# Starting the last three threshold searches closer together, with four sets of search state

## What was changed

Pairs 4, 5 and 6 start in rounds 44, 49 and 55 in place of 44, 55 and 66, so that up to four pairs are in flight, and the state of a search is kept in four sets. The rounds go from 98 to 87. The indexer work of a pair is spread over the rounds between the start of the pair before it and its own, and the attention of pairs 0 to 5 over rounds 33 to 44, 44 to 55, 55 to 66, 66 to 77, 77 to 82 and 82 to 87; that of pair 6 follows the last round, as before. The weight load is issued in round 67, which was round 77. A slot, the unit by which picks and output scaling are delayed, is now a bit that is there; before it was one of three places in a round, filled or not.

```diff
+        NB = 4
...
-            t = S.take([128, NF, 2], dt)
-            return [t[:, i, :] for i in range(NF)]
+            t = S.take([128, NB, 2], dt)
+            return [t[:, i, :] for i in range(NB)]
...
-        STAG = 11
+        START = (0, 11, 22, 33, 44, 49, 55)
...
-        for w in range(NP + NF - 1):
-            back = []
-            if w + 1 < NP:
-                back += idx_pieces(w + 1)
-            if w == 0:
-                back += attn_pieces([0, 1])
-            if 0 <= w - NF < NP:
-                back += attn_pieces(sorted(pair[w - NF]))
-            rounds = STAG if w < NP + NF - 2 else 32 - STAG * (NF - 1)
-            nslot = rounds * NF
-            if w == NP:
+        tasks = [(START[k - 1], START[k], idx_pieces(k)) for k in range(1, NP)]
+        tasks.append((0, 11, attn_pieces([0, 1])))
+        ATTN = (33, 44, 55, 66, 77, 82, 87)
+        for k in range(NP - 1):
+            assert ATTN[k] >= START[k] + 33
+            tasks.append((ATTN[k], ATTN[k + 1], attn_pieces(sorted(pair[k]))))
+        done = [0] * len(tasks)
+        for r in range(START[NP - 1] + 32):
+            live = [k for k in range(NP) if 0 <= r - START[k] < 32]
+            if r == START[NF] + 34:
                 order.append(("load",))
...
+            for t, k in enumerate(live):
+                i = r - START[k]
+                order.append(("bit", k, 31 - i))
+                if i == 31:
+                    order += [("post", k, 0), ("post", k, 1), ("sg", k, 0), ("sg", k, 1)]
+                    late += [(slots + 2, ("pick", k, 0)), (slots + 3, ("pick", k, 1))]
                 slots += 1
                 put_late(slots)
-                want = len(back) * (t + 1) // nslot
-                for p in back[done:want]:
-                    put(p)
-                done = want
+                for m, (r0, r1, todo) in enumerate(tasks):
+                    if r0 <= r < r1:
+                        want = len(todo) * ((r - r0) * len(live) + t + 1) // ((r1 - r0) * len(live))
+                        for p in todo[done[m]:want]:
+                            put(p)
+                        done[m] = want
+        put_late(slots + 4)
...
-                    b = k % NF
+                    b = k % NB
```

More of the change, by code:

```diff
@@ L927, in per_flight @@
         def per_flight(dt):
-            t = S.take([128, NF, 2], dt)
-            return [t[:, i, :] for i in range(NF)]
+            t = S.take([128, NB, 2], dt)
+            return [t[:, i, :] for i in range(NB)]
         cnt, sgn, gtd = [per_flight(F32) for _ in range(3)]
         cand, candx, drop, Ti, di = [per_flight(I32) for _ in range(5)]
-        UPI = [S.take([128, 2, 31], I32) for _ in range(NF)]
-        DNF = [S.take([128, 2, 31], F32) for _ in range(NF)]
+        UPI = [S.take([128, 2, 31], I32) for _ in range(NB)]
+        DNF = [S.take([128, 2, 31], F32) for _ in range(NB)]
         nn = per_flight(F32)
@@ L1014, in put_late @@
                     late.remove(item)
-        for w in range(NP + NF - 1):
-            back = []
-            if w + 1 < NP:
-                back += idx_pieces(w + 1)
-            if w == 0:
-                back += attn_pieces([0, 1])
-            if 0 <= w - NF < NP:
-                back += attn_pieces(sorted(pair[w - NF]))
-            rounds = STAG if w < NP + NF - 2 else 32 - STAG * (NF - 1)
-            nslot = rounds * NF
-            if w == NP:
-                order.append(("load",))
[L1027 to L1035, removed]
+        tasks = [(START[k - 1], START[k], idx_pieces(k)) for k in range(1, NP)]
@@ L1042, in phase_attn @@
+        assert all(n == len(todo) for n, (_, _, todo) in zip(done, tasks))
+        put_late(slots + 4)
         for p in attn_pieces(sorted(pair[NP - 1])):
@@ L1116, in act @@
                         e.wait_ge(isc_ok.sem, isc_ok.at(qt))
-                        if k >= NF:
-                            e.wait_ge(up.sem, up.at(("fin", k - NF)))
+                        if k >= NB:
+                            e.wait_ge(up.sem, up.at(("fin", k - NB)))
                         bias = 0.0
@@ L1176, in pool @@
                     if j == 31:
-                        if k >= NF:
-                            e.wait_ge(u_ok.sem, u_ok.at(pair[k - NF][1]))
+                        if k >= NB:
+                            e.wait_ge(u_ok.sem, u_ok.at(pair[k - NB][1]))
                         for g in range(2):
```

## The computation

```python
rel = relu(einsum('bqhd,bsd->bqhs', qi, ki))            # 4 indexer heads of 64
iscore = einsum('bqhs,bqh->bqs', rel, wi * w_scale)
iscore = where(key_pos <= pos_q, iscore, -inf)
_, idx = top_k(iscore, 256)
logits = einsum('bqhd,bqkd->bhqk', q, k[idx]) * a_scale  # 8 heads, one shared k and v
o = einsum('bhqk,bqkd->bqhd', softmax(where(valid, logits, -inf)), v[idx])
```

## Where the time went without the edit

| | |
|---|---|
| time, median of 3 | 1817.25 us (1815.28 to 1817.32) |
| profiled execution | 1815.76 us, span 1814.0 us |
| busy over the span | PE 1166.1 us, DVE 950.0, ACT 800.8, POOL 358.0 |
| DVE counts (L1241) | 224, 315.9 us |
| ACT counts (L1125) | 224, 304.4 us |
| ACT exponentials (L1132) | 136, 138.2 us |
| POOL compares (L1193) | 434, 176.6 us, idle before them 262.0 us |

### Profiler output for the unedited kernel

The page is one execution under the profiler, slowest core; times in us unless marked ns, Lnnn a source line. Parts: engine busy times, 40 slices in busy tenths (PEclk is TensorE's granted clock), DMA queues, the critical chain, the costliest instruction groups (busy, mean ns, idle before and its releaser), DMA issues. The chain is left out here.

```text
span 1814.0 us, 20324 instructions; the slowest of 8 cores (1807.7 to 1814.0 us)
## 1 busy us (share of the span) xinstructions
PE 1166.1 (64%) x5515; PEld 474.8 (26%) x5515; DVE 950.0 (52%) x1434; ACT 800.8 (44%) x1214; POOL 358.0 (20%) x1056
## 2 busy tenths in 40 slices
PE   2523558622100174556564559998859999999999
PEld 1213224300000010111110114443424444444444
DVE  2887836677998977867664433333522111111111
ACT  3622135568787597879786632222421110011100
POOL 0001020024453544536454300001000000000000
PEclk9766568855555587767766869999979999999999
DMA  7261420000000000000007022004995947335023
GB/s 160 70 93 21 72 72 1 1 0 7 6 1 0 1 1 7 6 7 7 13 7 121 20 45 43 0 1 108 265 198 86 134 66 155 105 47 70 1 70 94
DMA packets 90489, 98.97 MB, mean 55 GB/s; under 512 B 31796, under 2 KB 69720, under 8 KB 90360
## 3 DMA queue, kind: packets, MB, share of 16 engines
q0 software_dynamic: 42384, 41.69, 16.4%
q1 hardware_dynamic: 43680, 55.69, 11.3%
q10 hardware_dynamic: 4312, 0.28, 0.2%
HBM read 116.85 MB, written 21.10 MB: 76 GB/s over the span
## 5 line engine op out<-in xcount | busy, mean ns | idle before, releaser
L1241 DVE TENSOR_SCALAR_CACHE_REDUCE arena<-arena 128x1664 uint8<-128x1664 f32 (+6 forms) x224 | 315.9, 1410 | 109.4 <-POOL arena L1196 81.5
L1125 ACT ACTIVATE arena<-arena 128x1792 int8<-128x1792 f32 (+6 forms) x224 | 304.4, 1360 | 94.4 <-POOL arena L1196 87.2
L1193 POOL TENSOR_SCALAR arena<-arena 128x1 int32<-128x1 f32 x434 | 176.6, 414 | 262.0 <-DVE arena L1241 130.1
L1067 PE MATMUL psall<-arena 64*128 64x512 bf16 (+3 forms) x76 | 39.8, 524 | 268.6 <-ACT arena L1110 267.6
L1579 DVE TENSOR_TENSOR arena<-arena,psall 128x512 bf16<-128x512 f32 x88 | 60.5, 687 | 262.0 <-ACT arena L1569 262.0
L1569 ACT ACTIVATE arena<-psall 128x512 f32<-128x512 f32 x88 | 52.5, 597 | 325.5 <-PE psall L1550 325.5
L1548 PE MATMUL psall<-arena 128*128 128x512 bf16 x704 | 168.0, 382 | 12.2 <-PEq L1501 12.2
L1550 PE MATMUL psall<-arena 128*128 128x512 bf16 x704 | 167.2, 381 | 0.0
L1097 PE MATMUL psall<-arena 128*128 128x512 bf16 x136 | 63.4, 466 | 152.2 <-ACT arena L1132 131.9
L1561 PE MATMUL psall<-arena 128*128 128x512 bf16 x704 | 154.0, 382 | 4.0 <-DVE arena L1579 4.0
L1132 ACT ACTIVATE arena<-psall 128x1024 bf16<-128x1024 f32 x136 | 138.2, 1022 | 14.3 <-PE psall L1089 13.8
(11 more groups left out here) (254 smaller groups left out, 1841.9 us busy)
## 6 DMA issues: line engine op xcount, KB each, us to landing
arena<-x SPq DMA_DIRECT2D x32, 512.0 KB, 10.5
arena<-w_ffn_gate POOLq DMA_DIRECT2D x10, 1024.0 KB, 12.2
arena<-w_ffn_up POOLq DMA_DIRECT2D x10, 1024.0 KB, 18.1
x_scratch<-arena SPq DMA_DIRECT2D x16, 512.0 KB, 14.6
arena<-x_scratch SPq DMA_DIRECT2D x32, 256.0 KB, 3.9
y<-arena SPq DMA_DIRECT2D x32, 256.0 KB, 2.6
arena<-w_ffn_down POOLq DMA_DIRECT2D x2, 2816.0 KB, 30.8
arena<-w_in POOLq DMA_DIRECT2D x4, 1024.0 KB, 15.7
```

The lines of the kernel that those rows point to most:

```text
L1125: e.activation(out=junk_a[ca.n % 2][:, 0:width(qt)], in_=isc[qt], func=AF.Sign, bias=bias, accum_out=cnt[b][:, 1:2]).then_inc(ca.sem, ca.u ...
L1193: e.tensor_scalar(out=drop[b][:, g:g + 1], in0=cnt[b][:, g:g + 1], scalar1=off[g], scalar2=DNF[b][:, g, j:j + 1], op0=ALU.is_lt, op1=ALU.m ...
L1241: e.tensor_scalar(out=junk_d[:, 0:width(qt)], in0=isc[qt], scalar1=thr, scalar2=None, op0=ALU.is_ge, op1=ALU.add, accum_out=cnt[b][:, 0:1] ...
```

## On the chip

The edit hardly moved the run time (-0.31%).

The kernel after the change takes 1810.97 us (median of 18 runs; lowest 1809.32), the kernel before beside it 1816.62 us: 5.65 us less, a ratio of 0.9969 with a 95% interval of 0.9961 to 0.9977. Runs in the slower state, in which the cores of a die show a lower granted clock, are left out of the ratio on both sides. The profiled execution of after has a span of 1809.1 us.

A forecast was written before the change was run, and what follows sets the result against it. No single engine was taken to set the pace: VectorE, ScalarE and GpSimd share each bit, and the chain's delay is exposed with few pairs. -45 + 15 + 21 = -9 us gave 1808 us, range 1796 to 1818.

The forecast's parts named there:

- the shorter tail: From pair 4's last count to the last sign pass: about 63 us against 108, so 45 us less.
- the weight load: Its issue on GpSimd, read as stalls up to 8.18 us: some 15 us move into the rounds of three pairs.
- the moved bits: 17 bits moving into rounds of four pairs, at 1 to 1.95 us each: 17 to 33 us, say 21.
- six rounds of one pair at 18 us: Part of the shorter tail: the last pair's rounds alone, after pair 5's finish, were to take 18 us.
- GpSimd's 1.95 us a bit: With three pairs in flight, GpSimd was held for about 70 us of 100 by 36 bits.
- The stall of 8.18 us: Longest of the stalls before the change that the forecast took for the weight load's issue on GpSimd.
- the whole sum on the path: All of the -9 us was to shorten the kernel, since the merge starts only when this stage ends.
- The strongest way to slower: GpSimd saturates with four pairs, moved bits cost 33 us, the load stalls over 15 us: about 1822 us; slower had chance 0.15.

## Review

### Why the prediction was right in its number and wrong in its reasons

The forecast was 1808 us (1796 to 1818), by a sum of -45 us for the shorter tail, +15 us for the weight load and +21 us for the moved bits. Measured were 1810.97 us against 1816.62 us, a ratio of 0.9969 (0.9961 to 0.9977). The range holds it and the side is right, but by luck: what the forecast was about, 11 rounds fewer, gained nothing in the kernel as built, and the gain came from parts that it did not price. (A round is one bit of every pair in flight. The search lasts from the first to the last count of scores on ScalarE; the stage ends with VectorE's last output scaling.)

**The main cause.** The search is 12.7 us shorter (656.9 to 644.2 us) for two reasons beside the one in the title. First, the indexer and attention steps are spread evenly over the rounds: with the spreading alone the search was 4.7 us shorter (652.2 us). Second, a wait in mid-search is gone: VectorE stood 8.87 us at an output scaling for a small transfer that the weight load slowed, with its next counts behind it. With the load alone issued ten rounds earlier the search was 5.0 us shorter (651.9 us), with both 10.8 us (646.1 us; the new delays bring it to 644.1 us), and the kernel with both, but the old starts and the old delay of the scalings, took 1804.75 us (ratio 0.9934, 0.9921 to 0.9947). The earlier starts together with the new delays then take 6 us back, up to 1810.97 us. In the kernel as built the early load is not needed for this: with the load alone put back, the wait of 8.87 us did not return and the kernel took 1809.18 us (0.9957, 0.9944 to 0.997), no slower than with it.

**The shorter tail, priced at 45 us, was mis-sized.** Its stretch, from pair 4's last count to the last sign pass (ScalarE's pass over a tile's scores after its search), went from 108.4 to 81.7 us, 26.7 us in place of 45. And with only the starts put back (1802.22 us), the 22 rounds from round 76 to the last count took 76.2 us, against 63.9 us for the 11 rounds of the change: 12.3 us for 11 rounds. The forecast took six rounds of one pair at 18 us; in the change the six rounds of pair 6 alone begin at 620.9, 626.1, 628.6, 633.2, 638.7 and 644.8 us after the first count, nearly 5 us each, because the attention of pairs 4 and 5, 26 steps, is squeezed into the last ten rounds and ScalarE's counts stand behind its exponentials. A round of one pair had been cheap before: in the kernel before two of them with one exponential each took 4.2 us together, from 636.5 to 640.7 us.

**The moved bits, priced at 21 us, were cheaper.** With only the starts put back, round 76 begins 12.5 us earlier: 17 bits at 0.74 us. (15 of them go into rounds of four pairs, two into rounds that had a place free.) The forecast took GpSimd's 1.95 us a bit from all the time in which it did not stand idle ahead of a compare. That held the longer first bits of two pairs, and compares of 418 ns in the mean, which take 307 ns in the rounds of four; back to back a bit takes GpSimd 1.56 us. So 12.3 us saved stand against 12.5 us paid, and the search is as long with the old starts (644.1 us) as with the new (644.2 us).

**The weight load, priced at 15 us, was misread.** Its issue costs GpSimd 3.4 us wherever it stands. The stall of 8.18 us on ScalarE that the forecast put down to the issue was VectorE, standing 8.87 us at an output scaling whose reciprocals were still under way, with its next counts behind. The load is the cause in another way: its 5 MB kept the DMA engines busy, 0.81 of the time from 955 to 1000 us. With the load moved alone, the transfers of the scaling in that part of the search landed in 2.7 us (median) in place of 5.3 us, at most 3.7 in place of 8.9, and the wait was gone. The Trainium skill ("DMA: Bandwidth & Descriptors", section "Issuing engines are not separate DMA queues") says that transfers issued by different engines share the same 16 DMA engines and interleave; the trace agrees, by those landing times. The early load slows transfers as well, up to 9.8 us, but VectorE then stands a shorter time, at a reciprocal: as means of the 8 cores its mid-search wait fell from 8.4 to 3.6 us, 4.8 us less beside the 5.0 us that the search gained. In the kernel as built, where the long wait is gone either way, the early load costs 3.3 us of search (640.9 us with the load late, 644.2 us with it early). So the price of 15 us stands against 5.0 us of search gained when the load is moved in the kernel before, and 3.3 us lost in the kernel as built.

**The step that was missing: the stage does not end with the search.** The forecast put the whole sum on the path, since the merge starts when the stage ends, but it had nothing behind the last sign pass. There the change lost 10.2 us: from the last count to the end of the stage it takes 46.5 us in place of 36.3. The delay from a tile's output to its reciprocal is six slots. A slot was a third of a round, and the change makes it a bit that is there, so with one pair left six slots are six rounds of nearly 5 us: a tile copied out at 1007.66 us had its reciprocal at 1032.80 us, its scaling waited 5.33 us for the transfer at 1038.34 us, and the last pair's picks and the next output copy (5.44 us) waited behind it. With a round counted as three slots again, and nothing else, the reciprocal came at 1010.92 us, the stretch fell to 37.9 us and the kernel took 1801.62 us (ratio 0.991, 0.9896 to 0.9924). The search fell to 640.9 us with it, since another scaling no longer waited 3.66 us.

**Starts and slots cost only together.** Each alone, on top of spreading and early load, changes the time by a few us at most: the starts bring 1804.75 to 1801.62 us (with a search 5.2 us shorter), the slots 1804.75 to 1802.22 us, with intervals that overlap. Both together give 1810.97 us. With the old starts and the new slots, the same tile was copied out at 1002.51 us, its reciprocal came at 1019.17 us, and its scaling, at 1033.34 us, waited for no transfer. The likely reason is that the rounds of one pair are shorter there, some 2 us with one exponential, so that six of them delay a reciprocal less; no run separates that further.

**The strongest way to slower** was GpSimd saturated by four pairs. They did fill it: its idle ahead of the compares fell to 9.5 us in 55, of which 7.1 us lie between its own steps. ScalarE was as full, busy for 52.4 of the 55 us. The moved bits cost 0.74 us each, not 1.95.

What stays open: which of GpSimd and ScalarE sets the pace of the rounds of four pairs; why the moved load is worth 2.9 to 3.7 us of the whole time alone when it shortens the search by 5.0 us (its interval reaches from 0.9968 to 1.0); and the 2.1 us after the stage, which lie within the spread of the cores.

### What to carry to other kernels

In a program with one fixed order on engines that work in order, a delay counted in steps changes its length when the steps do: whoever shortens or thins a loop has to count again how long each early or late waiter now stands, and what stands behind it. Look at what an engine waited for on the engine before it in the chain, not only on the one that idles: the idle of ScalarE here led over GpSimd to VectorE and from there to a DMA. And a change of many parts is taken apart into its parts: here the part in the title was worth nothing as built, and two things beside it carried the gain, one of them a wait that more than one part of the change removes.

### What the runs showed of the hardware that had not been expected

A bulk load makes small transfers slow, though they are issued by another engine: the round trips of the scaling, 2.7 us in the median without the load, took 5.3 us beside it, and up to 8.9. With the load issued ten rounds earlier the slow transfers moved with it: up to 9.8 us beside the load, at most 3.7 us in the stretch that it had left.

GpSimd's compares are stretched while VectorE runs its scan over two inputs. In the kernel after, the pair of compares that takes 0.58 us elsewhere took 2.87 us, and ended 0.11 us after the scan. GpSimd's timeline and then VectorE's:

```profile
965.40 2.87 POOL L1194 TENSOR_SCALAR arena<-arena 128x1 int32<-128x1 f32 x2 [1.07 <-DVE arena L1242]
```

```profile
965.87 2.29 DVE L1269 TENSOR_TENSOR_SCAN arena<-arena 128x1024 f32<-128x1024 bf16 x1
```

The Trainium skill ("SBUF — State Buffer", section "Who interferes with whom") says that a VectorE instruction with two inputs in SBUF contends with a GpSimd instruction that reads SBUF, and that the later one waits. The two rows agree with that: of the two compares the first took 0.53 us, and the second, which began at 965.9 us as the scan ran, took 2.35 us. No run here took the scan away.
